# Squares, root and diagonals of the input norm six blocks later, the spreading products in the last quarter

## What was changed

The squares of tiles 3 and 4 move from blocks 6 and 8 to blocks 12 and 14, the root from block 9 to 15, the reciprocal and the diagonals from block 11 to 17. The spreading products and the turning of the norm and convolution vectors no longer stand between the third and the fourth quarter: they stand in the fourth, between its ki unit and its qi unit. The scratch for the squares lies in the last two of the 16 slices of xs instead of in wlo.

```diff
-        junk = at("junk", [P, D], F32, 40960)
+        junk = at("junk", [P, D], F32, 110080)
@@ ScalarE, in the loop over the 20 blocks
-                if n in (6, 8):
-                    squares(n // 2)
-                if n == 9:
+                if n in (12, 14):
+                    squares(n // 2 - 3)
+                if n == 15:
                     act.wait_ge(s_ssq, 5)
                     nc.scalar.activation(stat[:, 16:21], stat[:, 8:13], ACT.Sqrt, bias=stat[:, 0:1], scale=1.0 / D
                                          ).then_inc(s_sqrt, 1)
@@ VectorE, in the loop over the 20 blocks
-                if n == 11:
+                if n == 17:
                     dve.wait_ge(s_sqrt, 1)
                     ch.link(ve.reciprocal(stat[:, 16:21], stat[:, 16:21]))
@@ TensorE, in the loop over the four quarters
-                index_unit(Unit(-1, 3 + 2 * hf), 0, hf, t0, t0 + 4)
-                x_rows_turned(11 + 5 * kb, 14 + 5 * kb)
-                if kb == 2:
+                if kb < 3:
+                    index_unit(Unit(-1, 3 + 2 * hf), 0, hf, t0, t0 + 4)
+                    x_rows_turned(11 + 5 * kb, 14 + 5 * kb)
+                else:
                     pe.wait_ge(s_pool, 1)
                     pe.wait_ge(s_rd, 5)
                     pe.wait_ge(s_xe, 20)
...
                     ins.then_inc(s_ct, 1)
+                    index_unit(Unit(-1, 3 + 2 * hf), 0, hf, t0, t0 + 4)
```

## The computation

```
n = x * rsqrt(mean(x * x) + 1e-6) * norm_attn
q, k, v, qi, ki, wi, u = split(n @ w_in)        # qi: 16 heads x 64, ki: 64, wi: 16
qi, ki = rope(qi), rope(ki)
I[t, s] = sum_h w[t, h] * relu(qi[t, h] . ki[s])  # the indexer: the top keys per query
# then sparse attention, a convolution module, the output projection, and a SwiGLU FFN
```

## Baseline

| | |
|---|---|
| measured, median of 3 | 2329.43 us |
| profiled execution, its own time | 2328.19 us |
| its span | 2326.5 us |
| TensorE busy | 2253.3 us (97%) |
| VectorE busy | 1789.2 us (77%) |
| ScalarE busy | 1017.7 us (44%) |
| GpSimd busy | 515.4 us (22%) |
| mean granted TensorE clock | 0.994 of full speed |

### One profiled run, no edit

One profiled execution on the slowest core, in us unless ns is written; L12 is line 12 of the kernel. 1 busy time (PEld: TensorE's weight loads), 2 busy tenths in 40 slices (PEclk: granted clock), 3 DMA queues, 4 the chain that ended last, 5 costly groups with the idle time before them and its releaser, 6 DMA issues.

```text
span 2326.5 us, 47224 instructions
## 1 busy us (share of the span) xinstructions
PE 2253.3 (97%) x17188; PEld 2160.3 (93%) x17188; DVE 1789.2 (77%) x2551; ACT 1017.7 (44%) x1506; POOL 515.4 (22%) x534
## 2 busy tenths in 40 slices
PE   6989999999989998999999999999999999999998
PEld 6858999997659998999999999999999999999998
DVE  5897988997524549877777777777777888787997
ACT  6343344234432225444444444444444555454544
POOL 2434899741450102010100100101001011000000
PEclk9999999999999999999999999999999999999999
DMA  7533232223695453444544444435444587676743
GB/s 264 136 81 84 71 90 81 78 73 116 201 316 158 121 149 95 126 120 111 137 127 111 120 127 125 124 106 139 125 116 115 167 203 210 162 204 182 231 109 105
DMA packets 463697, 320.79 MB, mean 138 GB/s; under 512 B 25627, under 2 KB 438803, under 8 KB 462896
## 3 DMA queue, kind: packets, MB, share of 16 engines
q1 hardware_dynamic: 445776, 277.25, 41.7%
q0 software_dynamic: 17808, 42.07, 7.3%
HBM read 269.56 MB, written 50.54 MB: 138 GB/s over the span
## 4 chain that ended last, share of the span: by engine, by line
PE 78%; DVE 8%; issue 5%; POOL 3%; ACT 3%; DMA 1%; SPq 1%; DVEq 0%; POOLq 0%; ACTq 0%
PE ps L2562 18%; PE ps L2567 18%; PE ps L2570 18%; PE ps L2160 6%; PE ps L2193 5%; POOL y L790 3%; PE ps L2172 2%; PE ps L2197 2%; PE ps L2473 1%; DVE wl L1932 1%; DVE opH L1949 1%; PE ps L2320 1%; PE ps L2447 1%; DVE wr L1925 1%; PE ps L2493 1%
## 5 line engine op out<-in xcount | busy, mean ns | idle before, releaser
L1901 DVE TENSOR_TENSOR wp<-wr,wp 128x1024 fp32r<-128x1024 f32 x264 | 319.8, 1225 | 188.9 <-ACT wp L1183 186.7
L2562 PE MATMUL ps<-opX,wp 128*128 128x272 f32 x2464 | 360.6, 288 | 4.9 <-ACT t L1210 4.1
L2567 PE MATMUL ps<-opX,wp 128*128 128x272 f32 x2464 | 360.2, 288 | 1.3 <-DVE opX L1877 1.3
L2570 PE MATMUL ps<-opX,wp 128*128 128x272 f32 x2464 | 359.7, 288 | 1.7 <-DVE wp L1901 1.7
L1183 ACT CAST wp<-wr 128x1024 fp32r<-128x1024 f32 x264 | 273.5, 1052 | 177.7 <-DVE wr L1894 136.7
L2562 PEld LDWEIGHTS ps<-opX,wp 128*128 128x128 f32 x2464 | 329.1, 188 | 5.6 <-ACT t L1210 4.7
L2567 PEld LDWEIGHTS ps<-opX,wp 128*128 128x128 f32 x2464 | 329.1, 188 | 1.8 <-DVE opX L1877 1.8
L2570 PEld LDWEIGHTS ps<-opX,wp 128*128 128x128 f32 x2464 | 328.5, 188 | 2.3 <-DVE wp L1901 2.1
L2160 PE MATMUL ps<-xs,whi 128*128 128x272 f32 (+1 forms) x1856 | 310.3, 289 | 8.2 <-DVE xs L1376 3.9
L2160 PEld LDWEIGHTS ps<-xs,whi 128*128 128x128 f32 (+1 forms) x1856 | 261.9, 187 | 10.9 <-DVE xs L1376 4.3
L1932 DVE TENSOR_TENSOR wl<-wr,wh 128x768 fp32r<-128x768 f32 (+1 forms) x192 | 172.4, 899 | 49.3 <-ACT wh L1194 47.9
(11 more groups left out here) (348 smaller groups left out, 3583.7 us busy)
## 6 DMA issues: line engine op xcount, KB each, us to landing
wr<-in_w_gate SPq DMA_DIRECT2D x88, 512.0 KB, 4.3
wr<-in_w_up SPq DMA_DIRECT2D x88, 512.0 KB, 6.9
raw<-in_w_in SPq DMA_DIRECT2D x72, 512.0 KB, 3.8
wr<-in_w_down SPq DMA_DIRECT2D x96, 384.0 KB, 5.8
rawH<-hid_dram SPq DMA_DIRECT2D x21, 816.0 KB, 7.3
raw<-in_w_out SPq DMA_DIRECT2D x32, 512.0 KB, 5.3
xT_dram<-part POOLq DMA_DIRECT2D x24, 544.0 KB, 7.6
hid_dram<-hid SPq DMA_DIRECT2D x88, 136.0 KB, 1.8
```

What stands on the lines that cost most here:

```text
L1901: ve.tensor_tensor(w[:, 1, :, :], src[:, :, :], w[:, 0, :, :].bitcast(F32), ALU.subtract).then_inc(s_wlo, 1)
L2562: te.matmul(bank, whi_[:, t, :], op[:, 0, t, :], start=(i in (0, 1, 3) and t == 0), stop=False, skip_group_check=True)
L2567: te.matmul(bank, whi_[:, t, :], op[:, 1, t, :], start=False, stop=False, skip_group_check=True)
L2570: ins = te.matmul(bank, wlo_[:, t, :], op[:, 0, t, :], start=False, stop=(t == kk - 1), skip_group_check=True)
```

## On the chip

The edit hardly moved the run time (+0.24%).

The changed kernel takes 2334.01 us (median of 22 runs, 2327.87 to 2337.87) against 2328.27 us for the kernel before (22 runs): ratio 1.0024, 95% interval 1.0018 to 1.0030, so some 5.7 us slower. The profiled execution itself took 2329.69 us with a span of 2328.0 us, only 1.5 us above the span of before.

A forecast was written before the change was run, and what follows sets the result against it. The prediction took the chain from ScalarE's later vector copy to the first score products as deciding. With the first waits partly removed and about 3.3 us net added, 2329.4 + 3.0 gave 2332.5 us, range 2328 to 2337 us.

The forecast's parts named there:

- The chain moves whole: VectorE's casts, subtractions and rotary work from ScalarE's vector copy to the first score products: 14.8 us, ending about 68, not 64.51.
- TensorE arrives as before and waits 3.3 us: At the first score products, TensorE comes about when it does now, with only the same products, and waits some 3.3 us.
- The first pauses shrink: In the first 65 us, TensorE's waits of 2.5 and about 1.3 us for VectorE's low parts are partly removed.
- 0.5 to 1.5 us were foretold: Block 19's low part, before the last quarter, comes about 0.5 to 1.5 us after the 46.98 us of before.
- The sum of 3 us: First waits partly removed, later score products: about 3.3 us net added, written as 2329.4 + 3.0.
- Nothing later gives it back: In the index phase after the score products, TensorE's own work follows tile after tile and returns none of the lost time.
- The likeliest case, within 0.2%: Whole kernel's time within 0.2% of before, chance 0.63; slower by over 0.2% had 0.30, faster 0.07.

## Review

### Why the prediction was right, and where its size was off

**The main cause.** The kernel is slower because the first score products start later, and they start later because the spreading products and the turned vectors now come behind the first unit of the last quarter. ScalarE copies the vectors at 53.55 us instead of 49.70; its next weight casts stand behind that copy, VectorE's subtractions behind the casts, and behind those the copy of the norm's factor, the tables and the rotary work: 14.8 us in both kernels, so the end moves whole. TensorE then waits 2.25 us. The products' place alone, with the squares where they were, made the kernel 4.5 us slower (ratio 1.0020). The squares' place alone made no difference that can be measured (ratio 0.9999, 0.9990 to 1.0009); in its profile it starts the score products 0.66 us later. And with the two casts and subtractions taken out from behind the late copy, the kernel with the whole change took 2329.04 us (ratio 1.0001) instead of 2335.05. Some 0.8 us of that gain come from score products that take 2.14 instead of 2.95 us, a cost that the kernel before had too.

**The chain moves whole: right.** The prediction put the copy at 53.2 us and the score products at about 68; they came at 53.55 and 68.40.

**TensorE arrives as before and waits 3.3 us: partly wrong.** It waited 2.25 us, because it arrived about 1.7 us later itself (its last step before the score products, turning wT, starts at 65.73 instead of 64.06 us). It had done the third quarter's products at 47.65 us in the kernel before and began the last quarter's at 48.30, and a new pause of 0.49 us for ScalarE's copy of the ki rows stands at 56.46 us; the remaining 0.5 us is not broken down. The step "about when it does now, since it gets only the same products" is the one that failed. It cost the forecast nothing, as VectorE sets the start of the score products either way.

**The first pauses shrink: half right.** The prediction reads two waits for the other engines in this stretch; a third, of 1.34 us at 22.34 us for the low part of a weight unit, stands in the profile of the kernel before as well and plays no part. The pause in front of the second quarter went from 2.55 to 0.40 us as said. The one in front of the third did not shrink from 1.32 us but grew to 2.94, although its end came 0.96 us earlier (40.67 against 41.63): the earlier start of the second quarter had simply brought TensorE there sooner, and the moved squares set the end. A pause measures how long an engine waits, and not how late the work is. The first unit behind it then took 4.7 us instead of 3.2, at a lower clock, as the next point shows. The fourth quarter waits for block 19 in any case, and that block came 1.3 us later than before (48.24 against 46.98 us; 0.5 to 1.5 us were foretold), so neither the gain nor this loss reached further.

**The sum of 3 us: too small.** The term that was mis-sized is what the wait costs: it was taken as the delay of the score products' start, 3.3 us less a part, with nothing for the products behind it. The start moved 3.84 us, and the products themselves then lasted 3.97 us (4.32 in a second profile) instead of 2.95. The granted clock shows why. These are stretches of 4 us, with busy time and instructions by engine, then the granted clock of TensorE as a share of full speed, the DMA share and the GB/s; first the kernel before at 68 to 72 us, then the changed one at 41 to 45 and at 68 to 72 us, and its second profile at 68 to 76 us:

```profile
68.00:72.00 4.00, 4.00 (x23) 3.96 (x22) 3.91 (x8) 0.37 (x2) 3.68 (x8) 1.00 1.13 294
```

```profile
41.00:45.00 4.00, 4.00 (x22) 4.00 (x21) 2.86 (x6) 3.59 (x8) 0.00 (x0) 0.57 0.10 36
...
68.00:72.00 4.00, 3.60 (x12) 2.65 (x12) 3.94 (x5) 1.36 (x4) 3.72 (x7) 0.57 0.40 101
```

```profile
68.00:72.00 4.00, 2.89 (x10) 1.51 (x11) 3.90 (x6) 1.25 (x3) 3.10 (x6) 0.80 0.37 101
72.00:76.00 4.00, 4.00 (x12) 2.86 (x10) 3.91 (x7) 1.25 (x3) 3.67 (x8) 0.50 1.12 294
```

After both pauses of the first profile the clock has fallen: 0.57 as a mean is mostly the lower level, 1.2 GHz, where the kernel before ran at 2.4 GHz. In the second profile it fell later, in the midst of the score products, and was low for longer (0.50 from 72 to 76 us): the delay there grew from 4.6 us at the start of the first score products to 7.7 us at the second. In the stretch from 140 to 160 us the clock is 0.74 in the first profile, 0.83 in the kernel before and 0.91 in the second profile, and up to GpSimd's first run of index page loads (153.33 us in the kernel before) the delay grows from 4.9 to 6.2 us in the first (159.57) and shrinks from 7.7 to 6.1 in the second (159.46). The Trainium skill (TensorE: Matmul & The Clock Gate, "Part 1: The HAM clock gate") says that an idle TensorE is put back to half of its clock; the trace agrees, with 0.57 behind the pauses of 2.94 and 2.25 us, but the 2.55 us pause of the kernel before left the stretch behind it at 1.00. So a pause of this size may or may not cost more than itself, and that is the part that the sum left out: 1.0 us by the second score products in the first profile, 3.1 in the second, of which 1.4 in the first score products themselves. With it, delays of 4.9 and 7.7 us there, and of 6.2 and 6.1 us near 160 us, stand beside 5.7 and 6.8 us in the medians. That the clock alone accounts for the rest is argued from these profiles: no run has the wait without the low clock, and the interval of the ratio, 1.0018 to 1.0030, is 4.2 to 7.0 us.

**Nothing later gives it back: mostly right.** In one profile of the changed kernel TensorE's pause for index pages near 176 us was 2.47 us instead of 6.58, and that execution was quick, 2329.69 us. In a second profile it was 6.96 us, and nothing was given back. Why the pages came sooner in the one is not shown; no run isolates it, and the median says that it is not the rule.

**The forecast as a whole.** 2332.5 us stood against 2334.01 measured, inside the range, and slower as forecast. That the two lie only 1.5 us apart is partly luck: the forecast added 3.0 us to 2329.4, the median of 3 runs, and over 22 runs the kernel before took 2328.27, so the change itself cost 5.7 us, nearly twice the 3.0. Of the 2.7 us that are missing, the start of the score products accounts for 0.8 (3.84 against the 3.0 of the sum) and the clock at the score products for 1.0; the remaining 0.9 us is inside the interval. The likeliest case, within 0.2%, was not what came (0.24%, interval 0.18 to 0.30%, which still holds 0.2%): more by the clock than by the chain.

### What to carry to other kernels

When work is moved later on one engine, look for what stands behind its result on the others, and follow that queue to the next point where the first engine needs it. Here a 2 us block of products released a 14.8 us chain of which 4 us did not depend on it at all, and stood behind it only by order; putting those 4 us in front made the place of the block harmless. Where such a move opens a new pause on TensorE, allow for a lower clock behind it.

### What the runs showed of the hardware

Pauses of TensorE of much the same length left it with different clocks. The stretch behind the pause was at 1.00 after 2.55 us (kernel before), at 1.00 after 2.32 us (second profile of the changed kernel, 41 to 45 us), at 0.66 after 2.88 us (only the products late, 33 to 38 us) and at 0.57 after 2.94, 2.90 and 3.14 us (the changed kernel, only the squares late, and the changed kernel with the two casts ahead of the copy; 41 to 45 us); but 2.25 us in front of the score products were followed by 0.57 at 68 to 72 us. The two other profiles with that pause had 0.67 (only the products late) and 0.80 (second profile of the changed kernel) there, and the last went on at 0.50 from 72 to 76 us. So the fall did not always come right behind the pause. What the engine did before differs too: ahead of that last pause stand the four short turning products. The price on one unit: 24 products took 3.20 us at the upper level (kernel before) and 4.76 us where the clock had fallen (only the squares late).

ScalarE's table load of the root took 1.28 us in every profile, wherever it stood, and the root began 0.01 us behind it (39.91 + 1.28, then 41.20). The Trainium skill (ScalarE: Activation LUTs, "What ACT_TABLE_LOAD costs") has about 1.28 us for the load, and the trace agrees; the drain of about 1.38 us that it adds is not to be seen here.
